# First two modulation vectors of a conditioned transformer layer: float32 TensorE products in column groups in place of row dot products

## What was changed

The weights of vectors 0 and 1 come in eight blocks of 128 inputs by 2048 channels (1 MB each, all with a buffer of their own). For each block TensorE makes four float32 products with 32 stationary columns (the two conditioning vectors in columns 0 and 1, zeros in the rest) and 512 moving columns, into four groups of 32 partitions of one PSUM bank, accumulated over the eight blocks. ScalarE copies the bank, TensorE turns it with four transposes, and VectorE adds the bias and finishes the scale. The replicated conditioning vectors are loaded and passed through Silu later, for the other 72 tiles, whose first four loads now wait for the last of the products. VectorE takes the reciprocals of the first two chunks ahead of the vectors.

```diff
--- before.py
+++ after.py
@@ -248,6 +248,7 @@
     wfl_raw = put("wfl_raw", [128, KT, H], at=SMALL)
     wfl_hi = put("wfl_hi", [128, KT, H], F32R)
     wfl_lo = put("wfl_lo", [128, KT, H], F32R)
+    c_wide = put("c_wide", [128, KT, 32], at=SMALL + 4 * KT * H)
     qd0 = put("qd0", [128, 4, 2 * ST], at=SMALL)
     v_last = put("v_last", [128, 256])
 
@@ -260,14 +261,17 @@
...
-    ada_products = put("ada_products", [128, KT, T], at=ACTS_AT)
-    sq = put("sq", [128, KT, T])
+    sq = put("sq", [128, KT, T], at=ACTS_AT + 4 * KT * T)
+    mod_w = [put(f"mod_w{n}", [128, 2 * D], at=at) for n, at in enumerate(
+        [ARENA, ARENA + 4 * 2 * D, ARENA + 4 * 4 * D] + [ACTS_AT + 4 * 2 * D * n for n in range(4)] + [hf0_at])]
+    bump[0] = END
 
     k_new = put("k_new", [128, KT, ST], at=early_at)
     hf1 = put("hf1", [128, KT, CW], at=early_at)
@@ -466,47 +470,46 @@
     ADA_FIRST = 2 * KT
 
 
-    def by_gpsimd(n):
-        return n < ADA_FIRST and n % 2 == 0
-
-    def gpsimd_dots(n):
-
-        return sum(by_gpsimd(m) for m in range(n))
-
     def wait_ada(eng, n):
 
-        eng.wait_ge(sem("ada_done"), 2 * n - gpsimd_dots(n))
-        eng.wait_ge(sem("ada_product"), gpsimd_dots(n))
-
-    def ada_product(n):
-        return ada_products[:, gpsimd_dots(n) % 2, 0:D]
+        eng.wait_ge(sem("ada_done"), 2 * (n - ADA_FIRST))
 
     def setup_sync(eng):
         def load_x(c):
             eng.dma_start(x[:, :, chunk(c)], a["xT"][:, :, chunk(c)]).then_inc(sem(f"x_loaded{c}"), 16)
 
-        eng.dma_start(c_rep[:], a["c_rep"]).then_inc(sem("c_loaded"), 16)
-        load_ada(eng, 0)
-        load_ada(eng, 1)
+        def load_mod(n):
+            eng.dma_start(mod_w[n][:], a["w_mod"][n]).then_inc(sem("mod_last" if n == KT - 1 else f"ada_loaded{n // 2}"), 16)
+
+        eng.dma_start(c_wide[:], a["c_wide"]).then_inc(sem("cc_loaded"), 16)
+        load_x(0)
+        for n in range(3):
+            load_mod(n)
         eng.dma_start(params[:], a["params"]).then_inc(sem("params_loaded"), 16)
         eng.dma_start(b_ada[:], a["b_ada"]).then_inc(sem("params_loaded"), 16)
-        load_x(0)
-        for n in range(2, ADA_FIRST):
-            load_ada(eng, n)
-            if n == 6:
-                load_x(1)
-            if n == 10:
-                load_w(eng, 0)
+        load_x(1)
+        for n in (3, 4):
+            load_mod(n)
+        load_w(eng, 0)
+        for n in range(5, KT):
+            load_mod(n)
         load_x(2)
         load_w(eng, 1)
+        eng.wait_ge(sem("mod_k"), 1)
+        eng.dma_start(c_rep[:], a["c_rep"]).then_inc(sem("c_loaded"), 16)
         eng.dma_start(wfl_raw[:], a["w_fl"]).then_inc(sem("small_loaded"), 16)
         eng.dma_start(b_fgt_col, a["b_fgt"]).then_inc(sem("small_loaded"), 16)
         eng.dma_start(pad_mask[:], a["pad_mask"]).then_inc(sem("small_loaded"), 16)
 
+    ADA_BASE = (2, 2, 2, 1)
+
     def load_ada(eng, n):
-        if n >= ADA_RING:
+        at = n - ADA_FIRST
+        if at >= ADA_RING:
             wait_ada(eng, n - ADA_RING + 1)
-        eng.dma_start(ada_w[n % ADA_RING][:], a["w_ada"][n]).then_inc(sem(f"ada_loaded{n % ADA_RING}"), 16)
+        else:
+            eng.wait_ge(sem("mod_sum"), 1)
+        eng.dma_start(ada_w[at % ADA_RING][:], a["w_ada"][at]).then_inc(sem(f"ada_loaded{at % ADA_RING}"), 16)
 
     def setup_gpsimd(eng):
...
-        eng.wait_ge(sem("c_act"), 1)
-        for n in range(ADA_FIRST):
-            if by_gpsimd(n):
-                eng.wait_ge(sem(f"ada_loaded{n % ADA_RING}"), 16 * (n // ADA_RING + 1))
-                if gpsimd_dots(n) >= 2:
-                    eng.wait_ge(sem("ada_summed"), gpsimd_dots(n) - 1)
-                eng.tensor_tensor(ada_product(n), ada_w[n % ADA_RING][:], c_rep[:, 1, :], ALU.mult).then_inc(sem("ada_product"), 1)
         split_w_lo(eng, 0)
         for c in range(NC):
             h_lo_gpsimd(eng, 0, c)
@@ -532,49 +528,87 @@
     CONSTS = 5
 
     def setup_scalar(eng):
-        eng.wait_ge(sem("c_loaded"), 16)
-        eng.activation(c_rep[:], c_rep[:], ACT.Silu).then_inc(sem("c_act"), 1)
         def square(c):
             eng.wait_ge(sem(f"x_loaded{c}"), 16)
             eng.activation(sq[:, :, chunk(c)], x[:, :, chunk(c)], ACT.Square).then_inc(sem("sq_ready0"), 1)
 
-        for n in range(ADA_FIRST):
-            if by_gpsimd(n):
-                eng.wait_ge(sem("ada_product"), gpsimd_dots(n) + 1)
-                eng.activation(ada_product(n), ada_product(n), ACT.Copy,
-                               accum_out=mods[:, n // KT, n % KT, 1:2]).then_inc(sem("ada_summed"), 1)
-            if n == 3:
-                square(0)
-            elif n == 6:
-                eng.wait_ge(sem("const"), CONSTS)
-                norm_root(eng, 0, 0)
-            elif n == 8:
-                square(1)
-            elif n == 12:
-                norm_root(eng, 0, 1)
-            elif n == 13:
-                split_w_hi(eng, 0)
+        eng.wait_ge(sem("cc_loaded"), 16)
+        eng.activation(c_wide[:], c_wide[:], ACT.Silu).then_inc(sem("c_cols_act"), 1)
+        eng.wait_ge(sem("const"), CONSTS)
+        square(0)
+        norm_root(eng, 0, 0)
+        square(1)
+        norm_root(eng, 0, 1)
+        split_w_hi(eng, 0)
+        eng.wait_ge(sem("mod_sum"), 1)
+        eng.activation(mod_rows, ps[MOD_BANK], ACT.Copy).then_inc(sem("mod_sum"), 1)
         h_hi(eng, 0, 0)
         square(2)
         split_w_hi(eng, 1)
         h_hi(eng, 0, 1)
         norm_root(eng, 0, 2)
         h_hi(eng, 0, 2)
+        eng.wait_ge(sem("c_loaded"), 16)
+        eng.activation(c_rep[:], c_rep[:], ACT.Silu).then_inc(sem("c_act"), 1)
         eng.wait_ge(sem("small_loaded"), 48)
         eng.activation(wfl_hi[:], wfl_raw[:], ACT.Copy).then_inc(sem("wfl_split"), 1)
 
+    MOD_BANK, MOD_TURNED = 3, 4
+    mod_rows = mod_w[7][:, 0:512]
+
+    def mod_products(eng, n):
+
+        if n % 2 == 0 or n == KT - 1:
+            eng.wait_ge(sem("mod_last" if n == KT - 1 else f"ada_loaded{n // 2}"), 16 if n >= KT - 2 else 32)
+        for g in range(4):
+            last = eng.matmul(ps[MOD_BANK][32 * g:32 * g + 32, :], c_wide[:, n, :], mod_w[n][:, 512 * g:512 * g + 512],
+                              start=(n == 0), stop=(n == KT - 1), skip_group_check=True)
+        if n == 0:
+            last.then_inc(sem("mod_k"), 1)
+        if n == KT - 1:
+            last.then_inc(sem("mod_sum"), 1)
+
     def setup_tensor(eng):
+        eng.wait_ge(sem("c_cols_act"), 1)
         eng.wait_ge(sem("const"), CONSTS)
-        for c in range(2):
-            norm_sum(eng, 0, c)
+        norm_sum(eng, 0, 0)
+        for n in range(4):
+            mod_products(eng, n)
+        norm_sum(eng, 0, 1)
+        for n in range(4, KT):
+            mod_products(eng, n)
+        eng.wait_ge(sem("mod_sum"), 2)
+        for j in range(4):
+            last = eng.transpose(ps[MOD_TURNED][:, 128 * j:128 * j + 128], mod_rows[:, 128 * j:128 * j + 128], ident[:])
+        last.then_inc(sem("mod_sum"), 1)
+
+    def first_mods(eng):
+
+        eng.wait_ge(sem("params_loaded"), 32)
+        eng.wait_ge(sem("mod_sum"), 3)
+        turned = ps[MOD_TURNED].rearrange("p (j m h r) -> p m h j r", j=4, m=2, h=2)
+        for m in (1, 0):
+            for half in range(2):
+                at = slice(4 * half, 4 * half + 4)
+                bias = b_ada[:, KT * m + 4 * half:KT * m + 4 * half + 4].unsqueeze(2).to_broadcast([128, 4, 2])
+                last = eng.tensor_tensor(mods[:, m, at, :], turned[:, m, half, :, 0:2], bias, ALU.add)
+            last.then_inc(sem("mod_step"), 1)
+            if m == 1:
+                g = params[:, G_FFN1:G_FFN1 + KT].unsqueeze(2).to_broadcast([128, KT, 2])
+                eng.wait_ge(sem("mod_step"), 1)
+                eng.scalar_tensor_tensor(mods[:, 1], mods[:, 1], 1.0, g, ALU.add, ALU.mult).then_inc(sem("mod_step"), 1)
+        eng.sem_inc(sem("mod_step"), 1)
 
     def ada_tile(eng, n):
 
-        eng.wait_ge(sem(f"ada_loaded{n % ADA_RING}"), 16 * (n // ADA_RING + 1))
-        for s in range(1 if by_gpsimd(n) else 2):
-            if n + s:
-                eng.wait_ge(sem("ada_done"), 2 * n - gpsimd_dots(n) + s)
-            eng.tensor_tensor_reduce(ada_junk[:], ada_w[n % ADA_RING][:], c_rep[:, s, :], 1.0, 0.0, ALU.mult, ALU.add,
+        at = n - ADA_FIRST
+        if at == 0:
+            eng.wait_ge(sem("c_act"), 1)
+        eng.wait_ge(sem(f"ada_loaded{at % ADA_RING}"), 16 * (at // ADA_RING + 1 + ADA_BASE[at % ADA_RING]))
+        for s in range(2):
+            if at + s:
+                eng.wait_ge(sem("ada_done"), 2 * at + s)
+            eng.tensor_tensor_reduce(ada_junk[:], ada_w[at % ADA_RING][:], c_rep[:, s, :], 1.0, 0.0, ALU.mult, ALU.add,
                                      mods[:, n // KT, n % KT, s:s + 1]).then_inc(sem("ada_done"), 1)
         if n % KT == KT - 1:
             finish_mod(eng, n // KT)
@@ -582,11 +616,10 @@
     def finish_mod(eng, m):
 
         wait_ada(eng, KT * (m + 1))
```

(27 more changed lines are left out.)

## The computation

```python
def modulate(h, shift, scale):
    return h * (1 + scale[:, None, :]) + shift[:, None, :]

def ada_mod(c, w, b, n):
    m = jax.nn.silu(c) @ w + b
    return m.reshape(c.shape[0], n, D_MODEL)

def ffn_sublayer(x, mod, base, g, w1, w3, w2):
    h = modulate(rms_norm(x, g), mod[:, base], mod[:, base + 1])
    gate = 1 + mod[:, base + 2][:, None, :]
    return x + MACARON_W * gate * swiglu(h, w1, w3, w2)
...
        mp = ada_mod(c_prompt, w_ada[l], b_ada[l], N_MOD)
        ms = ada_mod(c_sample, w_ada[l], b_ada[l], N_MOD)
        xp = ffn_sublayer(xp, mp, 0, ffn1_norm[l], ffn1_w1[l], ffn1_w3[l], ffn1_w2[l])
        xs = ffn_sublayer(xs, ms, 0, ffn1_norm[l], ffn1_w1[l], ffn1_w3[l], ffn1_w2[l])
```

## Where the time went without the edit

| what | us |
|---|---|
| median of 3 runs | 1607.06 (1604.64 to 1610.11) |
| the profiled execution | 1608.72 |
| its span on the slowest core (core 2) | 1606.9; the other cores 1589.0 to 1604.7 |
| TensorE matmul busy | 1474.3 (92%) |
| VectorE busy | 943.3 (59%) |
| ScalarE busy | 578.6 (36%) |
| GpSimd busy | 439.7 (27%) |

### One profiled run, no edit

One profiled execution on the slowest core, in us unless ns is written; L12 is line 12 of the kernel. 1 busy time (PEld: TensorE's weight loads), 2 busy tenths in 40 slices (PEclk: granted clock), 3 DMA queues, 4 the chain that ended last, 5 costly groups with the idle time before them and its releaser, 6 DMA issues. The chain is left out here.

```text
span 1606.9 us, 24352 instructions; the slowest of 8 cores (1589.0 to 1606.9 us)
## 1 busy us (share of the span) xinstructions
PE 1474.3 (92%) x10213; PEld 1374.7 (86%) x10213; DVE 943.3 (59%) x1427; ACT 578.6 (36%) x850; POOL 439.7 (27%) x208
## 2 busy tenths in 40 slices
PE   1397999999999999999998989999898998898997
PEld 1296999999999999999996989999786898666775
DVE  5976476665746666470427747857443665456664
ACT  2441211111111211111124674574543455345554
POOL 3453233332333223232234334332311222000000
PEclk9697999999999999999999999999898999698999
DMA  7714223242222414211100222223366777764772
GB/s 236 241 50 134 105 79 132 79 158 86 99 105 79 160 58 151 106 53 53 53 27 1 65 89 97 98 89 108 120 184 182 234 192 200 263 217 151 263 279 79
DMA packets 65998, 206.94 MB, mean 129 GB/s; under 512 B 5984, under 2 KB 31344, under 8 KB 52192
## 3 DMA queue, kind: packets, MB, share of 16 engines
q1 hardware_dynamic: 63488, 200.45, 37.6%
q10 hardware_dynamic: 2400, 4.93, 0.8%
HBM read 190.30 MB, written 15.05 MB: 128 GB/s over the span
## 5 line engine op out<-in xcount | busy, mean ns | idle before, releaser
L461 PE MATMUL psum<-acts,w_hi 128*128 128x348 f32 (+1 forms) x1440 | 467.6, 325 | 23.0 <-DVE acts L710 21.4
L462 PE MATMUL psum<-acts,w_hi 128*128 128x348 f32 (+1 forms) x1440 | 465.1, 323 | 0.0
L463 PE MATMUL psum<-acts,w_lo 128*128 128x348 f32 (+1 forms) x1440 | 462.5, 321 | 0.0
L436 POOL TENSOR_TENSOR w_lo<-w_raw,w_hi 128x2048 fp32r<-128x2048 f32 x51 | 238.6, 4679 | 377.0 <-ACT w_hi L427 377.0
L427 ACT ACTIVATE w_hi<-w_raw 128x2048 fp32r<-128x2048 f32 x106 | 202.4, 1911 | 306.4 <-PE psum L463 186.1
L461 PEld LDWEIGHTS psum<-acts,w_hi 128*128 128x128 f32 x1440 | 272.2, 189 | 27.8 <-issue 22.7
L577 DVE CUSTOM_DVE_ANT_0 ada_junk<-ada_w,c_rep 128x1024 f32<-128x1024 f32 x168 | 275.9, 1642 | 27.9 <-DMA b_ada<-in_b_ada 11.8
L462 PEld LDWEIGHTS psum<-acts,w_hi 128*128 128x128 f32 x1440 | 272.0, 189 | 1.3 <-issue 0.5
L463 PEld LDWEIGHTS psum<-acts,w_lo 128*128 128x128 f32 x1440 | 271.7, 189 | 0.0
L824 DVE SCALAR_TENSOR_TENSOR x<-psum,mods,x 128x328 f32<-128x328 f32 (+1 forms) x352 | 160.6, 485 | 77.0 <-PE psum L463 76.8
L436 DVE TENSOR_TENSOR w_lo<-w_raw,w_hi 128x2048 fp32r<-128x2048 f32 x55 | 127.5, 2322 | 110.0 <-ACT w_hi L427 109.7
(11 more groups left out here) (305 smaller groups left out, 2055.3 us busy)
## 6 DMA issues: line engine op xcount, KB each, us to landing
w_raw<-in_w_blocks SPq DMA_DIRECT2D x106, 1024.0 KB, 7.4
ada_w<-in_w_ada SPq DMA_DIRECT2D x88, 512.0 KB, 4.3
v_ctx<-v_st SPq DMA_DIRECT2D x32, 256.0 KB, 3.4
kf<-k_ctx SPq DMA_DIRECT2D x32, 256.0 KB, 5.4
vs<-v_ctx SPq DMA_DIRECT2D x16, 512.0 KB, 6.2
k_ctx<-st ACTq DMA_DIRECT2D x8, 512.0 KB, 2.7
kc<-in_cache_k SPq DMA_DIRECT2D x4, 1024.0 KB, 8.8
vc<-in_cache_v SPq DMA_DIRECT2D x4, 1024.0 KB, 10.5
```

What stands on the lines that cost most here:

```text
L436: eng.tensor_tensor(w_lo[m][:], w_raw[n][:], w_hi[m][:].bitcast(F32), ALU.subtract).then_inc(sem(f"w_lo_{name}"), 1)
L461: eng.matmul(out, w[0], act[0], start=first, stop=False)
L462: eng.matmul(out, w[0], act[1], start=False, stop=False)
L463: return eng.matmul(out, w[1], act[0], start=False, stop=last)
```

## Expected

The prediction took VectorE's dot products to bound the setup stage, and weight arrival after the change. Sum: 1607 - 18.5 (vectors earlier) + 2 (Silu) = 1590.5 us, range 1581 to 1600 us.

## On the chip

Faster: a run takes 0.9% less time than it did.

The changed kernel took 1593.32 us in the median (1590.7 to 1595.18), against 1607.91 us before: a ratio of 0.991 with a 95% interval of 0.9891 to 0.993. The forecast was 1590.5 us, in a range of 1581 to 1600 us. In some executions beside the experiments the cores of one die ran at a lower granted clock (0.81 to 0.94, against about 0.96) and an execution took up to 1732 us; every time and ratio given here is of the others.

What follows compares the result with a forecast made beforehand.

Steps and rivals of the forecast that it cites:

- The dot products set the start of the feed-forward part before: Setup stage: VectorE's dot products run until the bias at 68.8 us; TensorE starts feed-forward products at 71.42 us; removal gains 18.5 us.
- The arrival of the weights sets it afterwards: Setup stage after the change: last weight block lands near 44.5 us, vectors ready near 50.5 us instead of 69.
- the forecast's way to a slower kernel: Setup loads: transfers hold only 167 GB/s, vectors at 83 us, end near 1623 us; chance of slower 0.04.
- The forecast's 12.5 MB: Load queue, said to stand ahead of the last 1 MB block: 8.4 MB of blocks, x, one weight block, small tensors.
- its 2.5 us on top of 12.5 MB at 300 GB/s: Load queue: added to 42 us to put the last block's landing near 44.5 us.
- TensorE keeps pace: Setup products on TensorE: column-group passes overlap, so one block takes about 1 us, or 2 us at the lower clock.
- The Silu behind h takes 2 us back: ScalarE, between h and the first gated product: Silu of the replicated vectors (1.91 us) costs 2 us.
- The earlier reciprocal gives little: VectorE's reciprocal ahead of the vectors: little gain, since ScalarE paces the second chunk; no size given.
- An earlier start moves the rest as a whole: From the first gated product (102.38 us) on: what follows is paced by it, so earlier vectors move the rest.

## Looking back

### Why the prediction was right, and which of its sizes were off

- **The dot products set the start of the feed-forward part before: right, and the main cause.** The forecast had VectorE's dot products as the limit of the setup stage. With all loads kept and the dot products cut to a sixteenth of their inputs, the old kernel had its vectors at 53.8 us instead of 67.9 us (means of eight cores), 14.0 of the 18.1 us that the change gained there, and it took about 0.992 of the time before (1593.5 and 1593.0 us beside 1606.3 and 1605.5 us). The other 4 us fit one instruction of VectorE at the end, a dot product on five cores and the addition of the bias on three, which took 3.4 to 4.3 us beside GpSimd's split of a weight block and 0.2 us elsewhere. The old kernel had the same meeting at whole length (one dot product of 5.28 or 5.39 us on every core), and in the changed one VectorE has nothing to do beside most of that split. What the vectors would take without it was not run. The smaller tiles and the ring of four buffers cost little by themselves: with the dot products nearly gone they deliver by 51 us. "Dot products" stands here for more than VectorE's own work: on the slowest core of the old kernel 16 of the 24 took 1.2 us each, and the other eight, 1.31 to 5.39 us, all ran partly beside an instruction of GpSimd. What they took beyond 1.2 us each is some 15 of the 44.0 us of all 24 (an estimate). The cut shortened GpSimd's products and ScalarE's sums too, so no run tells VectorE's own work and these meetings apart.
- **The arrival of the weights sets it afterwards: right, 2 us too early.** The forecast had the last block at 44.5 us; its products began at 46.7 us, having waited 1.4 us for it, with the transfers 0.96 to 1.00 busy at 300 to 342 GB/s in every window of 8 us from 16 to 48 us; a fall to 167 GB/s, the forecast's way to a slower kernel, did not come. With half of each block left unloaded the vectors came 9.4 us earlier, and the kernel took 0.984 of the time before, against 0.9915 for the changed kernel beside it. The forecast's 12.5 MB, called "ahead of" the last block, count that block too (eight blocks make its 8.4 MB), and its 2.5 us on top of 12.5 MB at 300 GB/s come from no row. By 46.7 us the transfers had moved 13.7 MB (293 GB/s in the mean), so some 1.2 MB had gone to requests behind the last block.
- **TensorE keeps pace: right.** On the slowest core it waited 0.67 to 1.40 us for each of the last three arrivals. The four products of a block take 1.07 us as eight passes of 512 columns, against 0.31 us for one pass of 348 columns over the whole array (4.95 us for sixteen); by that, eight passes one after the other would take 3.6 us (an estimate, in proportion to the columns). The Trainium skill, "TensorEngine Tiling (Array Packing)", Key Properties, says that tiles of the array can load weights and multiply in parallel; the trace agrees as to the products, with 1.07 us for the eight passes. The forecast allowed 6 us from the arrival to the vectors (up to 2 us for the products, 4 us for copy, transposes and bias); they took 1.07 and 2.2 us. It is luck that this made up for the later arrival: vectors at 49.8 us (mean of the cores), forecast 50.5 us.
- **The Silu behind h takes 2 us back: right in kind, too small.** It took back 3.2 us. The forecast counted its 1.92 us and left out that its table load, 1.28 us, moves with it. That load stood before behind the split of the third weight block on ScalarE, hidden by GpSimd's half of that split (4.6 us), which the first dot product of the feed-forward part waits out; now it stands ahead of both. With the Silu placed where ScalarE waits for VectorE anyway, the first and the second gated product both came 3.4 us earlier, with the vectors 0.2 us earlier, and the ratio went from 0.9915 to 0.9897, a step that the intervals of the times don't resolve.
- **The earlier reciprocal gives little: right.** From the first scaled tile to the end of h it took ScalarE 29.3 us before and after (slowest cores); it begins the second chunk only after its square and the split of a weight block, whatever VectorE has ready. No run moved the reciprocal alone.
- **An earlier start moves the rest as a whole: right.** Four loads of later tiles wait for dot products in the queue, and a weight block waits behind them, so the pace of the feed-forward part hangs on the first gated product. That block was issued at 117.30 us before and at 101.25 us after, on the slowest cores, where ScalarE then waited 7.86 and 8.11 us for it; and the fourth gated product came at 125.5 us and now at 111.0 us (means), 14.5 us earlier; the medians differ by 14.6 us. The sum forecast 16.5 us; the table load, which it left out, is 1.3 us of what is missing.

The timeline of the queue that issues the loads has that wait, in the kernel before and in the changed one:

```profile
108.18 9.07 SPq L509 DMA_DIRECT2D ada_w<-in_w_ada  x4
117.30 0.90 SPq L413 DMA_DIRECT2D w_raw<-in_w_blocks  x2
```

```profile
92.14 9.06 SPq L512 DMA_DIRECT2D ada_w<-in_w_ada  x4
101.25 0.91 SPq L417 DMA_DIRECT2D w_raw<-in_w_blocks  x2
```

### What to carry to other kernels

A matrix-by-two-vectors product that an elementwise engine forms by rows can go to an idle TensorE with the vectors as 32 stationary columns and the weights streaming through all column groups. Here the limit was then the arrival of the weights (1.07 us of products a block, transfers 0.96 to 1.00 busy), so the share of the transfers is what to look at first. Before pricing such a move, look at what the elementwise engine takes alone (here 1.2 us a dot product) and what it takes beside another engine (up to 5.39 us). When an activation with a table of its own moves, its table load moves too; price both, and put them where that engine waits anyway. A gain at one stage is best followed by the same event on all cores, from stage to stage: here 18.1, 16.3 and 14.9 us, which told where 3.2 us went while the intervals of the times could not.

### What the runs showed of the hardware that was not expected

A dot product on VectorE (two inputs from SBUF) that began during a long subtraction on GpSimd waited it out here, by its end, instead of running slower. Over 1024 elements it takes 1.22 us alone; in the old kernel, the changed one and the one with the Silu moved it took 3.44 or 4.89 us and ended 1.1 us after the subtraction. In the old kernel with the dot products cut to 64 elements it takes 0.23 us alone, and on the slowest core it took 3.83 us beside such a subtraction, ending 0.08 us after it. In the changed kernel the gated product, with one input from PSUM, began 0.37 us into the same subtraction and took its usual 0.52 us. The Trainium skill, "SBUF — State Buffer", Who interferes with whom, says that a VectorE instruction with two SBUF inputs contends with a GpSimd instruction that reads SBUF, that contention is an exclusive lock, and that the order of issue decides which of the two blocks; the trace agrees, by these ends.
